# Copying weight blocks with the chunk index outermost instead of the row index

### What does this kernel compute?

```python
def conv_gated_ffn(x, w_up, w_gate, conv_w, conv_b, w_down):
    u = x @ w_up
    g = causal_dwconv(x @ w_gate, conv_w, conv_b)
    return (jax.nn.silu(g) * u) @ w_down

def swiglu(h, w_gate, w_up, w_down):
    return (jax.nn.silu(h @ w_gate) * (h @ w_up)) @ w_down
```

### Which lines change?

Two of the three kinds of copies, `sums` and `firsts`, lose their rearrangement on both sides; `thirds` keeps it. Source and destination bytes are the same as before.

```diff
                 if k < 0:
                     a, b = PAIR_COPIES[n]
-                    pool.dma_start(sums[p0 + a:p0 + b].rearrange("k p n -> p k n"),
-                                   ws[d0 + 2 * a + 1:d0 + 2 * b:2].rearrange("k p n -> p k n")).then_inc(bases_copied, 16)
+                    pool.dma_start(sums[p0 + a:p0 + b], ws[d0 + 2 * a + 1:d0 + 2 * b:2]).then_inc(bases_copied, 16)
                 elif k < len(HALF_COPIES):
                     a, b = HALF_COPIES[k]
-                    pool.dma_start(firsts[p0 + a:p0 + b].rearrange("k p n -> p k n"),
-                                   ws[d0 + 2 * a:d0 + 2 * b:2, :, S:D].rearrange("k p n -> p k n"))\
-                        .then_inc(bases_copied, 16)
+                    pool.dma_start(firsts[p0 + a:p0 + b], ws[d0 + 2 * a:d0 + 2 * b:2, :, S:D]).then_inc(bases_copied, 16)
```

### What did one profiled run look like?

The page is one execution under the profiler, slowest core; times in us unless marked ns, Lnnn a source line. Parts: engine busy times, 40 slices in busy tenths (PEclk is TensorE's granted clock), DMA queues, the critical chain, the costliest instruction groups (busy, mean ns, idle before and its releaser), DMA issues.

```text
span 2300.8 us, 36762 instructions
## 1 busy us (share of the span) xinstructions
PE 2208.8 (96%) x13094; PEld 1896.4 (82%) x13094; DVE 1638.8 (71%) x2447; ACT 1200.5 (52%) x2126; POOL 714.3 (31%) x482
## 2 busy tenths in 40 slices
PE   8998799999999997999999899999999999999998
PEld 6666689988887876799988799998778867899986
DVE  6964556668853524766678889998658982899988
ACT  6664334446655544344456644456635574544465
POOL 6945732210257556522201131101111243311101
PEclk9999999999999998999999999999999999999999
DMA  6639942336689889323345223345354493233264
GB/s 207 198 122 270 237 120 92 104 121 204 196 236 202 263 188 193 119 93 108 100 165 188 91 94 109 104 166 195 103 214 150 127 158 97 87 106 109 100 220 142
DMA packets 117496, 350.73 MB, mean 152 GB/s; under 512 B 12496, under 2 KB 12496, under 8 KB 117328
## 3 DMA queue, kind: packets, MB, share of 16 engines
q1 hardware_dynamic: 76320, 242.91, 31.6%
q0 software_dynamic: 36928, 92.29, 18.6%
q10 hardware_dynamic: 4144, 14.16, 1.9%
HBM read 338.76 MB, written 94.37 MB: 188 GB/s over the span
## 4 chain that ended last, share of the span: by engine, by line
PE 74%; DMA 10%; DVE 8%; ACT 3%; issue 3%; POOL 2%; SPq 0%; DVEq 0%; POOLq 0%; ACTq 0%
PE banks L882 9%; PE banks L883 8%; PE banks L884 8%; PE banks L1180 5%; PE banks L1182 5%; PE banks L1181 5%; PE banks L1091 5%; PE banks L1093 5%; PE banks L1092 5%; DMA sums<-sums 4%; PE banks L1225 3%; PE banks L1227 3%; PE banks L1226 3%; DMA raw<-ws 3%; DMA thirds<-ws 2%
## 5 line engine op out<-in xcount | busy, mean ns | idle before, releaser
L1778 ACT ACTIVATE wH<-raw 128x1024 fp32r<-128x1024 f32 x363 | 380.5, 1051 | 429.5 <-DMA raw<-ws 152.4
L882 PE MATMUL banks<-xH,wH 128*128 128x512 f32 (+1 forms) x1080 | 415.0, 384 | 20.9 <-POOL wL L690 10.0
L883 PE MATMUL banks<-xL,wH 128*128 128x512 f32 (+1 forms) x1080 | 409.0, 379 | 0.0
L884 PE MATMUL banks<-xH,wL 128*128 128x512 f32 (+1 forms) x1080 | 408.6, 378 | 0.0
L690 POOL TENSOR_TENSOR wL<-raw,wH 128x1024 fp32r<-128x1024 f32 x110 | 288.4, 2631 | 352.6 <-ACT wH L1778 352.5
L882 PEld LDWEIGHTS banks<-xH,wH 128*128 128x128 f32 x1080 | 204.4, 189 | 68.5 <-issue 12.2
L884 PEld LDWEIGHTS banks<-xH,wL 128*128 128x128 f32 x1080 | 204.4, 189 | 38.3
L883 PEld LDWEIGHTS banks<-xL,wH 128*128 128x128 f32 x1080 | 204.7, 190 | 35.2
L817 POOL TENSOR_TENSOR wL<-raw,wH 128x1024 fp32r<-128x1024 f32 x36 | 95.5, 2654 | 271.1 <-ACT wH L1778 271.1
L1091 PE MATMUL banks<-wH,mixXH 128*128 128x512 f32 x312 | 122.7, 393 | 11.2 <-DVE mixXL L2925 7.0
L830 POOL TENSOR_TENSOR tmp<-tmp 128x1024 f32<-128x1024 f32 x12 | 34.7, 2901 | 309.8 <-ACT tmp L2091 309.8
(11 more groups left out here) (416 smaller groups left out, 6208.3 us busy)
## 6 DMA issues: line engine op xcount, KB each, us to landing
raw<-ws SPq DMA_DIRECT2D x327, 512.0 KB, 3.3
raw<-sums SPq DMA_DIRECT2D x44, 512.0 KB, 3.5
sums<-ws POOLq DMA_DIRECT2D x20, 1024.0 KB, 8.9
firsts<-ws POOLq DMA_DIRECT2D x44, 256.0 KB, 6.0
thirds<-ws POOLq DMA_DIRECT2D x44, 256.0 KB, 6.4
sums<-firsts POOLq DMA_DIRECT2D x44, 256.0 KB, 6.3
sums<-sums POOLq DMA_DIRECT2D x44, 256.0 KB, 6.3
raw<-ws SPq DMA_DIRECT2D x44, 256.0 KB, 3.0
```

What stands on the lines that cost most here:

```text
L882: pe.matmul(bank, wH[:, slot, cols], rh, start=start, stop=False)
L883: pe.matmul(bank, wH[:, slot, cols], rl, start=False, stop=False)
L884: return pe.matmul(bank, wL[:, slot, cols], rh, start=False, stop=stop)
L1778: act.activation(high_slot(c)[:, 0:w], raw_slot(c)[:, 0:w], ACT.Copy).then_inc(high_ready, 1)
```

### How fast was the old version?

| | us |
|---|---|
| median of 3 runs | 2302.92 |
| lowest, highest | 2298.68, 2303.18 |
| the profiled execution's own time | 2302.92 |
| its span in the trace | 2300.8 |
| TensorE busy (96% of the span) | 2208.8 |
| GpSimd busy (31%) | 714.3 |
| ScalarE busy (52%) | 1200.5 |

### What was predicted before the run?

TensorE, busy 96% of the span, was taken as the bound. Delays of 6 + 12 + 10 + 29 = 57 us in instances 0 to 3, added to 2302.92 us, gave 2360 us, with a range of 2301 to 2430.

### What happened to the run time?

Run time went up by 3.4%.

The changed kernel takes 2381.1 us (median of 4 runs, 2371.5 to 2386.2) against 2301.6 us for the kernel before (2298.7 to 2303.2): 1.034 times, 95% interval 1.031 to 1.038. It is slower by 79.5 us, and the forecast of 2360 (2301 to 2430) had the direction and the stages, with a sum of 57 us that is too small: by a fifth against the trace, by over a quarter against the medians. The profiled execution took 2374.1 us with a span of 2372.1, so the trace holds 71.3 us more than the span before; what follows explains these 71.3.

What follows compares the result with a forecast made beforehand.

Steps and rivals of the forecast that it cites:

- Issue time and piece length taken as nothing: GpSimd's issue of pair copies: 0 gained, at most 1 us in instance 0; 64 KB pieces gain 0 at 21 to 22 GB/s.
- Spread over two engines: Pair copies with outermost count 2 use two engines, 512 KB each, 24 us a copy; few engines, rotating, loads delayed: chance 0.6.
- my 1.5 + 24 us: Pair copy from issue to landing: 1.5 us to start, then 24 us of transfer on two engines.
- Loads land with the pair: Chunk loads issued behind a pair copy land when it is through, up to 24 us later, instead of after 3 to 10.
- `Firsts` on few engines: `firsts` copies, outermost count 4 or 3 at the source, take 4 or 3 engines; with 4, 256 KB each, 12 us.
- Instance 1 and the turn of `vT`: Instance 1: ScalarE comes to `vT` at about 658 instead of 645.0, TensorE waits without slack; 12 us.
- The first stop of instance 3: Instance 3: rounding at 1671.91 moves by up to 14.8 us, TensorE has about two chunks in hand; 9 us of 29.
- Instance 2: Rounding at 783.54 stands until 795, `bT` moves to 796 with 3 us of slack: 8 us, plus 2 for the fifth pair.
- The wait of instance 0 taken as fixed: Instance 0: normalization moves by 14 us, TensorE's 7.85 us wait at 215.56 absorbs part; 6 us, barrier delay 0 to 5.
- dealt by piece: Rival: each 64 KB piece goes to an engine of its own, loads keep 3 to 10 us; 2302 us, chance 0.18.
- hidden: Rival: few engines, but loads beside a copy take about 6 us and only barriers move, 0 to 5 us; about 2305, chance 0.12.
- always the same engines: Rival: pairs do not rotate, GpSimd's barrier in instance 0 comes at 337 instead of 211; about 2680 us, chance 0.10.

Runs made afterwards that it cites:

- instance 3 alone, second form: Against the kernel before: pair copies lose their rearrangement in instance 3 only, with rows of `sums` 4.5 KB apart so pieces stay 4 KB; 1.001 times, 2296.4 us.
- the pairs alone: Against the kernel before: only the pair copies (`sums`) lose their rearrangement, the `firsts` copies keep it; 1.034 times, 2374.2 us.

### Why was the prediction right, and where its sum was short?

- **Issue time and piece length taken as nothing: right.** The rate that I took, 21 to 22 GB/s, is too low for an engine with no others beside it: 0.26 MB in 9.7 us of engine time are 27 GB/s. The length of the piece has little part in that. With 4 KB pieces (instance 3 alone, second form, queues from 1682.8 to 1683.0) three pieces of the copy take 0.149 x 16 x 0.2 = 0.48 us, 26 GB/s, with three pieces of a load beside them:

```profile
q0 software_dynamic: 3, 0.01, 14.9%
q1 hardware_dynamic: 3, 0.01, 14.9%
```

- **Spread over two engines: right,** by the count of small packets and by the landings of 25.8 us. The size was met by another composition than my 1.5 + 24 us, and so in part by luck: eight turns of 2.4 us, a little for the load's own pieces between them, and some 3 us to start.
- **Loads land with the pair: right for these pieces.** I took it that a load waits until the pair is through. The engines take turns one for one, and a load has as many pieces on an engine as the pair has; with 4 KB pieces loads took 8 us beside a pair of 27.
- **`Firsts` on few engines:** their part was held to be small; alone they cost 0.4%.
- **Instance 1 and the turn of `vT`: right in place, short in size.** TensorE stopped 13.71 us at exactly that matmul, I had 12; the stage's lag is 15.9. The first stop of instance 3 (11.74, I had 9) is where the steps had it, and the three stops of the stage that are shown add up to 25.6, where I had 29.
- **Instance 2: right load, wrong place.** I let TensorE run to `bT` with 3 us in hand. It stopped earlier, for 10.31 us at a chunk of the projection that was at 784.28 before, with no idle time ahead of it: ScalarE's signal that a PSUM bank is free (L2241) stands behind the same late rounding. The 10 us came out, but with 3 us of slack that were not there and 2 us for the fifth pair.
- **The wait of instance 0 taken as fixed: this step failed.** I had 14 us for the delayed normalization, less 7.85 us of waiting at 215.56 that would absorb it, 6 in all, and a barrier that moves by 0 to 5 us "inside what follows". The delay was 202.78 - 187.24 = 15.5 us. But GpSimd's barrier, where that wait ends, moved from 211.29 to 221.81, by 10.5 us, so 2.87 of the 7.85 us stayed: 15.5 - 7.85 + 2.87 = 10.5. The chain of waits of the changed kernel, against the earlier trace rows, shows what moved it (start us, us, what):

```profile
169.31 25.62 DMA raw<-ws
...
203.38 18.14 DMA thirds<-ws
```

The same late load held GpSimd up, so that it issued its last copies 15.6 us later (203.38 against 187.82), and they landed sooner than before. The barrier was late by the load, not by slow copies. The size varies: in the trace of the pairs alone the same matmul starts at 219.46, 3.9 us late and without a wait. In instances 1 and 2 the barrier came 27 and 42 us later, and TensorE's own lag there is 26.4 and 41.8.

- **The clock was left out.** A stop of TensorE was priced at its own length. The stretches of 10 us behind the stops, changed kernel (the last three numbers are PE clock, DMA share, GB/s):

```profile
668.00:678.00 10.00, 9.62 (x55) 8.21 (x56) 4.43 (x6) 8.30 (x16) 7.89 (x6) 0.74 0.46 144
821.00:831.00 10.00, 10.00 (x36) 7.10 (x37) 0.00 (x0) 4.48 (x6) 4.55 (x4) 0.71 0.40 134
1727.00:1737.00 10.00, 10.00 (x38) 7.96 (x38) 7.97 (x13) 3.77 (x5) 2.28 (x2) 0.78 0.92 332
1792.00:1802.00 10.00, 9.93 (x55) 7.76 (x56) 5.72 (x9) 5.40 (x18) 0.56 (x2) 0.79 0.14 52
1820.00:1830.00 10.00, 9.96 (x56) 7.81 (x57) 5.70 (x9) 5.08 (x18) 1.08 (x1) 0.83 0.26 80
```

and the kernel before at the places of the first two:

```profile
645.00:655.00 10.00, 9.35 (x63) 7.92 (x64) 4.95 (x7) 8.88 (x17) 7.35 (x6) 1.00 0.98 317
784.00:794.00 10.00, 10.00 (x67) 7.51 (x67) 0.69 (x1) 5.72 (x8) 5.69 (x4) 1.00 0.99 341
```

The granted clock is at 2.4 GHz for a part of each stretch and at 1.2 for the rest, where it was at 2.4 throughout. The five means leave (0.26 + 0.29 + 0.22 + 0.21 + 0.17) x 10 = 11.5 us undone that full speed would have done. That is worked out from the rows, not shown by an experiment. The page rows bear it out: for the same 13094 matmuls TensorE is busy 2218.5 us against 2208.8, 9.7 more, and idle 153.6 against 92.0, 61.6 more. The traced forms without a loss of 1% have 2202.0 to 2209.9 us, so the busy part of the loss is 9 to 16 us. My 57 us were a sum of stops, and the stops alone it nearly met; most of what it lacked of the 71.3 is TensorE running slower behind them. In instance 0 the kernel before stops too, so the clock adds little there.

- **The other three cases** fell: dealt by piece by the 14 idle engines, hidden by the loads of 19 us and more, always the same engines by the barrier of instance 0, which moved by 10.5 us and not by 126.

The profiled execution lies 7 us under the changed kernel's median; the other runs reach 2386. What these 7 us are is open.

### What carries over to other kernels?

Look at the outermost count of both sides of a transfer as it is built, after contiguous dimensions have merged: tidier source code can turn 128 into 2. A transfer that nobody waits for can still be the slowest thing on the path, if it gives a few of the shared engines long turns while loads that need all of them are under way; price it as (pieces on its slowest engine, up to as many as the load has there) x (length of a turn). Ask of every wait that is to absorb a delay whether the delay moves its end as well. And price a stop of TensorE at more than its own length, by the clock rows behind a stop of similar size.

### What did the runs show of the hardware that was not expected?

- The queues of a DMA engine changed after single pieces of 64 KB as of 4 KB: five load pieces beside four long ones in 5.5 us, and a load that took 19 us or 8 us with nothing but that length changed.
- Eight engines were enough. Pairs on eight engines with 64 KB pieces measured 1.001 (0.999 to 1.002), on two 1.034.
- By the counts, an engine with no part in a transfer gets as many small packets as a working one gets packets of data (2240 more for 20 pairs, 35840 more with 4 KB pieces), so the packet line of the page tells the number of engines without a view by engine.
- One engine moved 27 GB/s in 64 KB pieces and 26 in 4 KB pieces where few engines worked, against about 21 in the crowded stretches before.
- After stops of TensorE of 4 to 14 us the mean granted clock over the next 10 us was 0.71 to 0.83.
